# Router logits from the unnormed residual, and the routing of tiles 0 to 3 moved under the last output projection

## The edit

The router's weights are multiplied by the modulation's scale, and its shift becomes 16 numbers (`shl`), so that logits are taken from the transposed residual x and multiplied by each token's 1/rms afterwards. Tiles 0 to 3 get their logits and choice between the pieces of tile 4's projection, which is now cut into four of 256 columns; only tile 4 is routed behind it. The choice compares each value with its three neighbours on either side in rows padded with a very low number, in place of all 16 pairs with a tie mask. Ranks are counted in two parts. On TensorE the modulation blocks 10 and 11 come after the matmuls that name the first rows. The load of expert 0's down weights (the third load of the second stage of SyncE's list) waits for the first two gathers; before, that of expert 1 did. Some buffers move.

```diff
-    for i in range(1, TT + LAG):
-        if 1 < i < TT:
-            plan.append((("wo", i, 0), "D"))
-        if i >= LAG:
-            plan += [(("hT", i - LAG, 0), "A"), (("hT", i - LAG, 1), "A")]
-        if i < TT:
-            plan.append((("wo", i, 1), "D"))
-        if i >= TT:
-            plan += [(("lgT", i - TT), "A"), (("lg", i - TT), "A")]
-    for j in (10, 11):
-        plan += [(("ada", j), "A"), (("adT", j), "A")]
-    plan += [(("rank",), "D"), (("first", 0), "D"), (("first", 1), "D"), (("table",), "D"), (("gateT",), "A")]
+    plan.append((("wo", 1, 1), "D"))
+    for i in range(2, TT - 1):
+        plan.append((("wo", i, 0), "D"))
+        if i == 2:
+            plan += [(("shl",), "D"), (("hT", 0, 0), "A"), (("hT", 0, 1), "A")]
+        plan += [(("hT", i - 1, 0), "A"), (("hT", i - 1, 1), "A"), (("wo", i, 1), "D")]
+    plan += [(("wo", 4, 0), "D"), (("hT", 3, 0), "A"), (("hT", 3, 1), "A"), (("wo", 4, 1), "D"), (("lgT",), "A"),
+             (("lg", 0), "D"), (("wo", 4, 2), "D"), (("hT", 4, 0), "A"), (("hT", 4, 1), "A"), (("wo", 4, 3), "D"),
+             (("rank", 0), "D"), (("hT", 4, 2), "A"), (("lg", 1), "D"), (("rank", 1), "D"),
+             (("first", 0), "D"), (("first", 1), "D"), (("ada", 10), "A"), (("adT", 10), "A"), (("ada", 11), "A"), (("adT", 11), "A"),
+             (("table",), "D"), (("gateT",), "A")]
     return plan
...
@@ -496,6 +500,9 @@
 
         for q in range(3):
             sp.wait_ge(S["psum_full"], NTH[LOADS[NLOAD - 3 + q][1]] + 1)
+            if q == 2:
+                for b in range(2):
+                    sp.wait_ge(xg_in[b], 16)
             load(0, q, 0)
             if q == 0:
...
-            if r == 2:
-                for b in range(2):
-                    sp.wait_ge(xg_in[b], 16)
             load(1, r, 1)
...
-        def h2_out_of_psum(i):
-            for hf in range(2):
-                b = filled(act, "hT", i, hf)
-                evac(h2T[:, 4 * hf:4 * hf + 4, i * P:(i + 1) * P], b[:, :].rearrange("p (k n) -> p k n", k=4))
+        def hT_out(i, part):
+            b = filled(act, "hT", i, part)
+            k, n = ((0, 4), (4, 2), (6, 2))[part] if i == TT - 1 else (4 * part, 4)
+            evac(h2T[:, k:k + n, i * P:(i + 1) * P], b[:, 0:n * P].rearrange("p (k n) -> p k n", k=n))
 
         rms2(0)
         aT(4)
-        for i in range(1, TT + LAG):
-            if i >= LAG:
-                h2_out_of_psum(i - LAG)
-            if i < TT:
+        rms2(1)
+        for i in range(TT - 1):
+            if i >= 2:
                 rms2(i)
-            if i == TT:
-                b = filled(act, "lgT", 0)
-                evac(adr[:, :], b[:, 0:P])
-                b = filled(act, "lg", 0)
-                evac(rw[:, 0:(TT - 1) * NE].rearrange("p (q e) -> p q e", e=NE),
-                     b[:, 0:P].rearrange("p (q e) -> p q e", q=4)[:, :, 0:NE], ACT.Sigmoid)
-            if i == TT + 1:
-                b = filled(act, "lgT", 1)
-                evac(adr[:, :], b[:, 0:P])
-                b = filled(act, "lg", 1)
-                evac(rw[:, (TT - 1) * NE:TT * NE], b[:, 0:NE], ACT.Sigmoid)
+            for part in range(2):
+                hT_out(i, part)
+        b = filled(act, "lgT")
+        evac(adr[:, :], b[:, 0:P])
+
+        part_sums = st[:, 0, 0:4]
+        act.wait_ge(S["z_ready"], 1)
+        sc.activation(rw[:, 0:(TT - 1) * NE], zb[:, 0:(TT - 1) * NE], ACT.Sigmoid).then_inc(S["aff_ready"], 1)
+        link(sc.activation(part_sums[:, 3:4], ss[:, 1, 0:1], ACT.Sqrt))
+        act.wait_ge(h2_out[1], 32)
+        emptied(act, "wo", 4, 2)
+        sc.activation(h2[:, 1, 0:768], x[:, 4, 0:768], ACT.Square, accum_out=part_sums[:, 0:1]).then_inc(S["ssq2_ready"], 1)
+        hT_out(4, 0)
+        hT_out(4, 1)
+        emptied(act, "wo", 4, 3)
+        link(sc.activation(h2[:, 1, 768:D], x[:, 4, 768:D], ACT.Square, accum_out=part_sums[:, 2:3]))
+        hT_out(4, 2)
+        act.wait_ge(S["ms2_ready"], TT)
+        sc.activation(ss[:, 1, 4:5], part_sums[:, 2:3], ACT.Sqrt, scale=1.0 / D,
+                      bias=part_sums[:, 1:2]).then_inc(S["sqrt2_ready"], 1)
+        sc.activation(part_sums[:, 3:4], part_sums[:, 3:4], ACT.Sigmoid)
+        emptied(act, "lg", 1)
+        sc.activation(rw[:, (TT - 1) * NE:TT * NE], zb[:, (TT - 1) * NE:TT * NE], ACT.Sigmoid).then_inc(S["aff_ready"], 1)
         for j in (10, 11):
...
+        def router_rows():
+
+            dve.wait_ge(S["small_in"], 16 * 3)
+            dve.wait_ge(S["mod_ready"], 7)
+            terms = pa_[:, 0:256].rearrange("p (s k e) -> p s k e", s=2, k=KD)
+            v.tensor_tensor(wr_lat[:, 0:P].rearrange("p (k e) -> p k e", k=KD), wr,
+                            mod[:, 4, 1, :].unsqueeze(2).to_broadcast([P, KD, NE]), ALU.mult)
+            v.tensor_tensor(wr_ctx.rearrange("p (k e) -> p k e", k=KD), wr,
+                            mod[:, 4, 0, :].unsqueeze(2).to_broadcast([P, KD, NE]), ALU.mult)
+            v.memset(wr_lat[:, P:P + NE], 0.0)
+            v.memset(ext, LOW)
+            v.memset(ext2, LOW)
+            for c in range(2):
+                ins = v.tensor_tensor(terms[:, c], wr, mod[:, 3, c, :].unsqueeze(2).to_broadcast([P, KD, NE]), ALU.mult)
+            link(ins)
+            v.tensor_reduce(wsh.rearrange("p (s e) -> p s e", s=2), terms.rearrange("p s k e -> p s e k"),
+                            AX.X, ALU.add).then_inc(S["wrs_ready"], 1)
+
+        for i in range(TT - 1):
             if i:
                 add_mixed(i, 0)
+            if i == 2:
+                b = filled(dve, "shl")
+                evac(shl, b[:, 0:2 * NE].rearrange("p (s e) -> p s e", s=2))
             add_mixed(i, 1)
             if i == 0:
                 norm(0)
@@ -1057,69 +1096,124 @@
             link(v.reciprocal(ss[:, 2, i:i + 1], ss[:, 1, i:i + 1]))
             if i == 0:
                 filled(dve, "aT", 4)
-            if i == 4:
-                dve.wait_ge(S["bc2_in"], 16 * 2)
             if i >= 2:
                 dve.wait_ge(h2_out[i % 2], 16 * (i // 2))
-                filled(dve, "hT", i - 2, 1)
-            ins = v.scalar_tensor_tensor(h2[:, i % 2, :], x[:, i, :], ss[:, 2, i:i + 1],
-                                         bc[:, 2, :] if i < 4 else bc2[:, 0, :], ALU.mult, ALU.mult)
-            if i < TT - 1:
-                ins.then_inc(S["hn_ready"], 1)
-            else:
-                link(ins)
-                v.tensor_tensor(h2[:, i % 2, :], h2[:, i % 2, :], bc2[:, 1, :], ALU.add).then_inc(S["h2_last"], 1)
-
-
-        dve.wait_ge(S["small_in"], 16 * 3)
+            v.scalar_tensor_tensor(h2[:, i % 2, :], x[:, i, :], ss[:, 2, i:i + 1], bc[:, 2, :],
+                                   ALU.mult, ALU.mult).then_inc(S["hn_ready"], 1)
+            if i == 0:
+                router_rows()
+
+        n = TT * NE
         dve.wait_ge(S["rest_in"], 16)
-        n = TT * NE
-        aff = rw[:, 0:n]
+        part_sums = st[:, 0, 0:4]
         W = ra[:, 4736:5120]
-        sel, cnt, hot = W[:, 0:n], W[:, n:2 * n], rw[:, n:3 * n].rearrange("p (k n) -> p k n", k=2)
-        sel2, tmp = pb_[:, 160:160 + n + NE], W[:, 3 * n:4 * n]
-        misc = W[:, 4 * n:4 * n + 64]
-        gsc, gcnt, ing = misc[:, 0:20], misc[:, 20:40], misc[:, 40:60]
+        aff, hot, cnt = rw[:, 0:n], rw[:, n:3 * n].rearrange("p (k n) -> p k n", k=2), rw[:, 3 * n:4 * n]
+        sel2, tmp = pb_[:, 160:160 + n], W[:, 3 * n:4 * n]
+        beaten = pb_[:, 80:80 + TT * NG]
+        pairsum, against, against2 = pa_[:, 0:192], W[:, 0:384], pa_[:, 0:96]
 
         def three(ap):
             return ap.rearrange("p (i e) -> p i e", i=TT)
 
-        def beats(values, groups, out):
-
-            w = 16 * groups
-            mine = values.rearrange("p (g e) -> p g e", g=groups).unsqueeze(3).to_broadcast([P, groups, 4, 4])
-            other = values.rearrange("p (g e) -> p g e", g=groups).unsqueeze(2).to_broadcast([P, groups, 4, 4])
-            more, same = (z[:, 0:w].rearrange("p (g e f) -> p g e f", g=groups, e=4) for z in (pa_, pb_))
-            link(v.tensor_tensor(more, other, mine, ALU.is_gt))
-            link(v.tensor_tensor(same, other, mine, ALU.is_equal))
-            tie = K("tie").unsqueeze(1).to_broadcast([P, groups, 16])
-            sf, mf = (z[:, 0:w].rearrange("p (g f) -> p g f", g=groups) for z in (pb_, pa_))
-            link(v.tensor_tensor(sf, sf, tie, ALU.mult))
-            link(v.tensor_tensor(mf, mf, sf, ALU.add))
-            link(v.tensor_reduce(out, pa_[:, 0:w].rearrange("p (g f) -> p g f", f=4), AX.X, ALU.add))
-
-
+        def window(buf, g0, g, at):
+
+            a = buf[:, 10 * g0:10 * (g0 + g)].rearrange("p (g w) -> p g w", w=10)[:, :, at:at + 4]
+            return bass.AP(a.tensor, a.offset, [list(q) for q in a.ap] + [[1, 3]])
+
+        def mine(buf, g0, g, w):
+
+            return buf[:, 10 * g0:10 * (g0 + g)].rearrange("p (g w) -> p g w", w=10)[:, :, 3:7].unsqueeze(3).to_broadcast([P, g, 4, w])
+
+        def beaters(buf, g0, g, out):
+
```

(313 more changed lines are left out.)

14 lines of the change are left out of this document (8 added, 6 removed).

## The computation

```python
xp = xp + g1 * mix_and_project(...)
h2 = rms_norm(xp, norm2_g[l]) * (1.0 + sc2) + sh2
xp = xp + g2 * grouped_moe(h2, w_router, b_router, moe_w_gate[l], moe_w_up[l], moe_w_down[l])

def grouped_moe(h, w_router, b_router, w_gate, w_up, w_down):
    t = h.reshape(B * L, D)
    aff = jax.nn.sigmoid((t @ w_router).astype(jnp.float32))
    sel = aff + b_router.astype(jnp.float32)
    gscore = lax.top_k(sel.reshape(-1, N_GROUPS, EXPERTS_PER_GROUP), 2)[0].sum(-1)
    gbest = jnp.argmax(gscore, axis=-1)
    in_group = (jnp.arange(N_EXPERTS) // EXPERTS_PER_GROUP)[None, :] == gbest[:, None]
    _, idx = lax.top_k(jnp.where(in_group, sel, -jnp.inf), TOP_K)
    wsel = jnp.take_along_axis(aff, idx, axis=-1)
    wsel = wsel / jnp.sum(wsel, axis=-1, keepdims=True)
    gate = jnp.sum(jax.nn.one_hot(idx, N_EXPERTS, dtype=jnp.float32) * wsel[..., None], axis=1)
    hid = jax.nn.silu(jnp.einsum('td,edf->tef', t, w_gate)) * jnp.einsum('td,edf->tef', t, w_up)
    y = jnp.einsum('tef,efd->td', hid * gate[:, :, None].astype(hid.dtype), w_down)
```

## The kernel as it stood

| | before |
|---|---|
| time, median of 3 | 708.8 us (703.83 to 711.14) |
| the profiled execution: time, span | 707.55 us, 705.7 us |
| mean granted TensorE clock, share of full | 0.981 |
| PE busy | 658.0 us (93%) |
| DVE busy | 239.0 us (34%) |
| ACT busy | 146.6 us (21%) |
| POOL busy | 153.6 us (22%) |
| DMA | 185.77 MB, mean 263 GB/s |
| chain that ended last | PE 86%, DMA 7%, SPq 2%, issue 2%, DVE 2% |

### Profiler output for the unedited kernel

One profiled execution on the slowest core, in us unless ns is written; L12 is line 12 of the kernel. 1 busy time (PEld: TensorE's weight loads), 2 busy tenths in 40 slices (PEclk: granted clock), 3 DMA queues, 4 the chain that ended last, 5 costly groups with the idle time before them and its releaser, 6 DMA issues.

```text
span 705.7 us, 13777 instructions
## 1 busy us (share of the span) xinstructions
PE 658.0 (93%) x5894; PEld 443.5 (63%) x5894; DVE 239.0 (34%) x509; ACT 146.6 (21%) x332; POOL 153.6 (22%) x183
## 2 busy tenths in 40 slices
PE   3799999999999999999899999999999999988875
PEld 2556555656456775544589777877686677646632
DVE  5310089920035884323467211001101011001186
ACT  6102210111146773112221011011100110001122
POOL 6117950820024541121110300000100000000320
PEclk9999999999999999999999999999999999999988
DMA  9995760606977203192386999989999999999643
GB/s 324 389 300 95 249 239 1 239 0 268 310 237 297 105 2 121 32 382 93 132 307 227 310 392 359 393 293 374 388 364 384 375 383 389 388 412 420 229 189 140
DMA packets 50882, 185.77 MB, mean 263 GB/s; under 512 B 7456, under 2 KB 9913, under 8 KB 46592
## 3 DMA queue, kind: packets, MB, share of 16 engines
q1 hardware_dynamic: 43408, 163.18, 62.3%
q0 software_dynamic: 7296, 21.58, 9.3%
q10 hardware_dynamic: 112, 0.04, 0.0%
HBM read 162.55 MB, written 22.31 MB: 262 GB/s over the span
## 4 chain that ended last, share of the span: by engine, by line
PE 86%; DMA 7%; SPq 2%; issue 2%; DVE 2%; ACT 1%; POOL 0%; ACTq 0%; DVEq 0%
PE bank L1904 18%; PE bank L1607 12%; PE bank L1731 10%; PE bank L1922 6%; PE bank L1670 5%; PE bank L1931 4%; DMA rb<-in_moe_w_up 4%; PE bank L1612 4%; PE bank L1550 3%; PE bank L1568 3%; PE bank L1912 3%; DMA slots<-in_w_ada 3%; PE bank L1765 2%; PE bank L1885 2%; PE bank L1626 2%
## 5 line engine op out<-in xcount | busy, mean ns | idle before, releaser
L1904 PE MATMUL bank<-rc,rb 128*64 128x108 f32 (+6 forms) x1536 | 89.0, 257 | 2.0 <-issue 1.1
L1904 PEld LDWEIGHTS bank<-rc,rb 128*64 128x64 f32 (+1 forms) x1536 | 87.8, 146 | 4.6 <-issue 2.9
L1607 PE MATMUL bank<-ra,slots 128*128 128x512 f32 x192 | 83.3, 594 | 0.4 <-DVE ra L945 0.4
L1731 PE MATMUL bank<-slots,rc 128*128 128x512 f32 x160 | 69.9, 593 | 0.0
L1607 PEld LDWEIGHTS bank<-ra,slots 128*128 128x128 f32 x192 | 36.2, 190 | 45.5 <-issue 44.5
L1490 POOL COPY gi<-ridx 128x1 uint32<-128x1 uint32 x16 | 4.1, 257 | 233.4 <-PE bank L1885 212.2
L601 ACT ACTIVATE rb<-bank 128x512 f32<-128x512 f32 (+1 forms) x64 | 30.3, 524 | 109.5 <-PE bank L1607 49.7
L960 DVE SCALAR_TENSOR_TENSOR re<-re,cwT 128x670 f32<-128x670 f32 x60 | 52.3, 952 | 0.0
L1731 PEld LDWEIGHTS bank<-slots,rc 128*128 128x128 f32 x160 | 29.9, 190 | 34.9 <-issue 34.9
L1379 POOL TENSOR_TENSOR mod<-mod,vecT 128x8 f32<-128x8 f32 (+1 forms) x8 | 19.6, 2452 | 128.9 <-ACT mod L601 128.9
L1904 PE MATMUL bank<-rc,slots 128*64 128x96 f32 (+3 forms) x896 | 43.5, 242 | 2.5 <-issue 2.5
(11 more groups left out here) (311 smaller groups left out, 886.3 us busy)
## 6 DMA issues: line engine op xcount, KB each, us to landing
slots<-in_w_ada SPq DMA_DIRECT2D x10, 2048.0 KB, 12.6
slots<-in_moe_w_gate SPq DMA_DIRECT2D x8, 2048.0 KB, 14.2
rb<-in_moe_w_gate SPq DMA_DIRECT2D x8, 2048.0 KB, 16.3
slots<-in_moe_w_up SPq DMA_DIRECT2D x8, 2048.0 KB, 17.3
slots<-in_moe_w_down SPq DMA_DIRECT2D x8, 2048.0 KB, 17.5
rb<-in_moe_w_up SPq DMA_DIRECT2D x8, 2048.0 KB, 16.5
rb<-in_moe_w_down SPq DMA_DIRECT2D x8, 2048.0 KB, 14.5
scratch_yd<-rb SPq DMA_DIRECT2D x1, 7680.0 KB, 21.2
```

The lines of the kernel that those rows point to most:

```text
L1607: ins = mm(b[:, :], w[:, k, m * P:(m + 1) * P], hT[:, k, 0:NLAT], start=k == 0, stop=k == KD - 1)
L1731: ins = mm(b[:, :], mT[:, k, i * P:(i + 1) * P], wo[k // 4][:, k % 4, 512 * hf:512 * hf + 512], start=k == 4, stop=k == 3)
L1904: ins = mm(bank[q + h][a * m:a * m + m, f * n:f * n + n], w[:, k, o:o + m], rows[:, k, 0:n], start=k == 0, stop=k == KD - 1)
```

## On the chip

The kernel now needs 2.5% more time.

| | before | after |
|---|---|---|
| time, median | 709.12 us (4 runs, 703.83 to 711.14) | 727.15 us (4 runs, 720.54 to 729.36) |
| ratio to before, 95% interval | | 1.0251 (1.0164 to 1.0337) |
| the profiled execution: time, span | 707.55, 705.7 us | 729.36, 727.5 us |
| mean granted TensorE clock | 0.981 | 0.966 |
| PE busy | 658.0 us | 664.1 us |

The kernel is 18 us slower (12 to 24 by the interval); the forecast was 706 us, at most 711. The profiled execution is the slowest of the four, so between the two traces the difference is 21.8 us.

The account below looks back on a forecast made before the run. The prediction took TensorE's 25.2 us wait on routing as the bound, with nearly full transfers behind. A 6 us gain shrinks to 2 to 4 behind the modulation blocks; the end gains 3: 708.8 - 3 = 706 us, between 700 and 711.

Parts of the forecast that it names:

- the gain that was forecast: At the kernel's end: 3 us won, 708.8 - 3 = 706 us; chance 0.15 of faster by over 1%.
- The projection ends about 3.9 us later, near 351: Last output projection: routing work moved under it makes it end about 3.9 us later than 347.03 us.
- The three terms named for the 3.9: Work moved under the projection: logits of tiles 0 to 3 (1.95 us), transposes of tile 3 (0.87), part of tile 4 (0.66).
- The first gather issues near 361.5: Routing after the projection: only tile 4 is left, so the gather issues near 361.5 instead of 367.25 us, rows near 366.
- The modulation blocks behind it give back all but 2 to 4 us: TensorE after the first gather's matmuls: blocks 5.4 us, keep-warm 2.7, from 360.3 to 368.4 to 370.5; 2 to 4 won, not 6.
- The transfer lost while expert 0's down weights wait is made up: Weight loads: down0 waits for gathered rows; 6 MB follow 366 and end near 382 us, about where they ended before.
- The strongest way to end slower: Lost transfer (about 10 us idle) never made up, clock falling from 352 to 360: costs 5 us, 714 us; slower 0.07.
- A gain at the experts' start reaches the end, less some waits for weights: Experts to the end: the last experts wait for transfers, so of 2 to 4 us on TensorE the end gains 3 us.

## Afterwards

### Why the prediction was wrong

**The main cause is a scratch write that was given a buffer with a store on it.** The squares of a row are wanted only for their sum; their elements go to a scratch area. Before, that area was free (`junk2`). The change puts it into the other h2 buffer, with a wait for the store of the rows that stand there. This line and that of the second cause, neither of which is in the part of the diff that is shown with the change:

```diff
-            sc.activation(junk2, x[:, i, :], ACT.Square, accum_out=ss[:, 0, i:i + 1]).then_inc(S["ssq2_ready"], 1)
+                act.wait_ge(h2_out[(i + 1) % 2], 16 * ((i + 1) // 2))
+            sc.activation(h2[:, (i + 1) % 2, :] if i else junk2, x[:, i, :], ACT.Square,
+                          accum_out=ss[:, 0, i:i + 1]).then_inc(S["ssq2_ready"], 1)
...
             if turn(i, b) == 1:
+                pool.wait_ge(S["sel_full"], 1)
                 gate_rows()
```

So the square of tile 1 must wait until tile 0's rows have been stored. That store is issued at 299.18 us, at most 4 us behind three weight loads of 2 MB, and lands 11.57 us later. The same store took 11.3 us in the kernel before, where nothing waited for it. ScalarE holds back the router's first evacuations, VectorE the next addition, and TensorE idles 5.1 us in the projection and then runs below full clock (0.85 from 312 to 335 us; 32 matmuls take 16.03 us, not 13.73). With the squares in free columns the kernel took 717.23 us: 9.0 us over before instead of 18.0. So half of the loss is this one wait with what followed from it.

**The second cause is the order on GpSimd's queue** (the second added wait in the diff above). The one-hot rows moved into the area where the gate rows are to be loaded, so the gate rows' store and load now wait until TensorE has transposed the one-hot rows (422 us instead of 396 us). Behind them in the same queue stands the gather of the wide expert's 32 extra rows; it issues at 431.83 instead of 405.05, lands 12.22 us later, and TensorE waits 5.7 us for it, with the clock at 0.91 from 440 to 480. With that gather ahead of the gate rows' store the kernel took 721.38 us, 4.8 us less than the change alone; with the squares mended as well it went from 717.23 to 712.20 us. With both mended 14.0 of the 18.0 us are gone. But 712.20 us is still over the 711 us that the forecast allowed at most, and slower than before, not faster: the gain that was forecast is not there either.

Point by point (some times below are counted from the end of the context's attention, ahead of all that the change moves, since the trace before is 1.8 us behind the others there):

- *The projection ends about 3.9 us later, near 351.* It ended at 358.44; with both waits gone, at 351.09. The step that failed is that nothing but work was counted: the prediction took the projection as running without a pause and gave the two new waits no price, ScalarE's for a store and GpSimd's for TensorE. The work itself came near: with both waits gone the stretch is 5.8 us longer, 1.5 of it TensorE waiting once for VectorE's addition, so 4.3 us of work. The three terms named for the 3.9 add up to 3.5.
- *The first gather issues near 361.5.* With both waits gone 361.15, against 367.25 before. The shorter choice is real: the row numbers are ready at 360.26 instead of 366.97 us. The gather then waited 0.9 us more for the store of tile 4's rows, which the prediction did not name.
- *The modulation blocks behind it give back all but 2 to 4 us.* They gave back all, and more. The row transposes began at 371.91 us with both waits gone (372.23 before), not at 368.4 to 370.5, and the gate matmuls 1.4 us later than before, counted as above. The mis-sized term is the clock. Before, its half-speed stretch (0.50 from 369 to 371 us) fell on the keep-warm matmuls, which took 4.41 us. The prediction had them at full clock, 2.7 us, which is right (2.68), but the half-speed stretch did not go away: it came sooner, 0.50 from 357 to 365 us. There the first block took 3.57 us, not 1.88, and twelve of the matmuls that name the first rows took 2.69 us, where twenty took 2.37 before; so the blocks began at 362.13, not at 360.3.
- *The transfer lost while expert 0's down weights wait is made up.* Right, within the spread of the runs. With that wait put back on expert 1's, and the other two waits gone, the kernel took 713.39 us against 712.20.
- *The strongest way to end slower was that lost transfer and the clock, 714 us.* The clock did fall at that place, though TensorE waited for only 0.9 us there, and it cost an estimated 3.0 us (1.7 on the modulation block, 1.3 on the matmuls that name the first rows), against 1.7 us on the keep-warm matmuls before. The transfer cost nothing that the runs show. Most of the loss lay in neither: it was in a pause ahead of that stage and a gather behind it.
- *A gain at the experts' start reaches the end, less some waits for weights.* The sum had no term for a pause that the change could add behind the first gather. Two came that no wait explains: 1.9 to 2.2 us in the transposes of an expert near 563 us, and a longer idle between the last expert and the tail, 11.2 us instead of 6.0 and still 9.4 with both waits gone. With the 1.4 us above they are more than the 4.0 us that are left; the waits for weights are 1.8 us shorter. With 56 matmuls that never run placed ahead of the tail's code the idle was 10.3 us, and with 8 of them in the kernel before 6.7 us. This part is not explained.

On the store that held the squares: the Trainium skill, "DMA: Bandwidth & Descriptors", section on the anatomy of a DMA on the SWDGE path, gives a fit of about 2.0 us plus the bytes at 436 GB/s for one DMA. By that page a store of 512 KB would take an estimated 3.2 us. The trace agrees where no load is in flight (the stores at 331.79 and 346.42 us landed after 2.9 us). For the store that matters it shows 11.57 us, so beside three weight loads, and behind two loads of 512 KB on its own queue, the fit does not hold, and the measurement decides. No run tells which of these loads held it.

On reading such a row: the Trainium skill, "Perfetto Trace Analysis", section on DMA instructions from GpSimd, says that the profiler ends them when the descriptors are written, not when the data has moved. The trace agrees: the store's row on GpSimd is 0.58 us long and the chain has it landing 11.57 us after its start.

### What to carry to other kernels

When a change gives a scratch result a new home, look at who else holds that buffer: a write that nobody reads still waits for the last store out of it, and a store's landing must be priced beside the loads that are in flight then. In the same way, a buffer that moves takes everything with it that stands behind the new wait in an in-order queue; put the item that TensorE needs first ahead of the one that only needs the buffer. Work that hid in a wait costs its full time once the wait is shortened, here partly at half clock. And before times of two traces are subtracted, a stage that the change does not touch should be level in both.

### What the runs showed of the hardware that was not expected

- A store of 512 KB from GpSimd's queue landed after 11.57 us (11.3 in the kernel before), beside 6 MB of weight loads issued from SyncE in the 4 us before, and behind two loads of 512 KB on the same queue; the other four stores of this size from that buffer took 2.9 to 5.4 us.
- One block of 64 modulation matmuls took 3.57 us, and an equal block 1.88 us almost directly behind it. With both waits gone the granted clock was 0.50, the lower of its two levels (1.2 GHz), from 357 to 365 us, although TensorE had waited for only 0.9 us in all since 345 us; its matmuls there were short ones.
- Between the last expert and the tail TensorE idles 6.0 to 11.2 us with nothing to wait for but the code behind three branches; in the kernel before, instruction packets land near 669 and 672 us and TensorE starts at 674.48; with both waits gone they land near 669 and, two of them, 675 us, and it starts at 679.35. What sets the difference is open. Another pause that no wait explains, near 563 us, came in all six profiled kernels with the change (1.9 to 2.2 us) and in neither without.
